# ScalarE told which table to load ahead of each norm, and shorter bursts of unread products at the transitions

## The chip, the cores and the metric

The kernel runs on one core of a Trainium2 chip. The metric is the device time of one execution in microseconds (us). An execution is made of instructions on TensorE (PE in the rows; PEld is its weight load), VectorE (DVE), ScalarE (ACT), GpSimd (POOL) and SyncE (SP), which run their own lists in order and wait for one another on semaphores.

## The reference

The program is a chain of two blocks of two layers each, in float32, on 512 tokens of width 1024. Every layer of the first block is a feed-forward net, a mixer and a second feed-forward net; a layer of the second block is a mixer and an mlp, with 256 tokens of context in its first layer. Each of them begins with this norm, and a conditioning vector gives scale, shift and gate:

```
def rms_norm(x, gain):
    y = xf * lax.rsqrt(jnp.mean(xf * xf, axis=-1, keepdims=True) + EPS)
    return (y * gain.astype(jnp.float32)).astype(x.dtype)
```

The mixer of the first block runs sliding-window attention with normed q and k (`rms_norm` per head), a linear recurrence whose output goes through a group norm, and a short convolution. That of the second block runs an mLSTM (with a norm of each head's output), a Fourier mixing and a convolution of 31 taps with a norm and SiLU behind it. After a mixer or mlp of the second block the output itself is normed before it is added to x.

## The kernel before

A token is a column: x lies transposed in SBUF as 8 tiles of 128 x 512 (`XC`). A weight comes in units of 512 KB, streamed by SyncE into 4 slots; ScalarE casts a unit to its high half (`WH`, L1012), VectorE subtracts it to get the low half (`WL`, L1601), and TensorE makes three products of each pair of tiles (high by high L469, low by high L470, high by low L471). Each engine's program is a Python function that writes the instructions out in order, so the order is by hand.

Between two stages lies a **transition**. The last eviction adds to x, ScalarE squares each tile (`residual`, L1024), VectorE adds the squares up (L1648), TensorE multiplies the sum by a matrix of ones (L508), which leaves the sum over all rows in each row of a bank. Then `rstd` makes 1/sqrt in two steps on ScalarE: Ln at L1019, Exp with scale -0.5 at L1021. VectorE multiplies x by it (L1666), ScalarE applies scale and shift (L1056) and casts (L1059), VectorE makes the low half (L1670), and TensorE can begin the next stage. While TensorE waits it runs `keep_busy` (L502): products of ones by ones into bank 7 that nobody reads, 8 ahead of the sum and 16 behind it at most transitions.

Other places with the same pair are `post_factors` (L1526, L1530, the output's norm in the second block), the attention's q and k norms, the group norm, the convolution's norm (followed by SiLU, L1408) and each `mlstm_tail` (the norm of an mLSTM head, which VectorE applies at L2271 and TensorE takes at L932), which stands between the weights' Exp of one head and the next.

Of the kernel before, what the change touches and what calls it, by code (L numbers as in the profile page):

```python
# [109 lines left out]
def build(nc, a, known):  # L110
# [336 lines left out]
    def pe_program():  # L447
# [53 lines left out]
            for _ in range(n):  # L501
                pe.matmul(bank[b][:, 0:P], ones[:], ones[:], start=True, stop=True)  # L502

        def sum_squares(tag, j, nt, b, beside=(8, 16)):

            keep_busy(7, beside[0])
            pe.wait_ge(DVE.sem, DVE.at("ss", tag, j, KD - 1))
            pe.matmul(bank[b][:, 0:nt], ones[:], SS[j], start=True, stop=True).then_inc(PE.sem, PE.tick("sumsq", tag, j))  # L508
            keep_busy(7, beside[1])
# [279 lines left out]
        def project(l):  # L789
            tag = ("mix2", l)  # L790
            if l == 0:
                sum_squares(tag, 0, T, 4)
            else:
                rounds(norm_sum(tag, 0, TC, T, 4, NORM_2[0], 7))
                keep_busy(7, 16)
            opening(ids["conv", l], HH, HL, tag, norm_sum(tag, 1, 0, TC, 5, NORM_2[1]))

            pe.wait_ge(DVE.sem, DVE.at("lo", tag, 1, KD - 1))
            stage_units(("four", l), HH, HL)
            stage_units(("gate", l), HH, HL)  # L800
            values = [value(l, i) for i in range(4)]
            for i in range(4):
                next(values[i])
                if i:
                    next(values[i - 1])
            for q, u in enumerate(ids["o", l]):
                unit(u, HH, HL)
                if q == 0:
                    next(values[3])
            unit(ids["qk", l][0], HH, HL)  # L810
            gates(l)
            stage_units(("qk", l), HH, HL, begun=1)
# [157 lines left out]
        def post_sums(tag, us, ctx):  # L970

            if ctx:
                assert us[-SLOTS] % SLOTS == 3
                pe.wait_ge(DVE.sem, DVE.at("evict", us[-SLOTS]))
            for j, (t0, nt) in enumerate(parts2(ctx)):
                sum_squares(tag, j, nt, 4 + j, (0 if j else 8, 28 if j == ctx else 0))

        def block2(l):
            ctx = l < DEPTH - 1
            project(l)  # L980
            pe.wait_ge(ACT.sem, ACT.at("evict", ids["qk", l][-1]))
            rounds(fourier(l, ctx), *(later(0 if t0 else 7, conv31_finish(l, t0, nt)) for t0, nt in parts2(ctx)))
            mlstm(l, ctx)
            finish_out(l, ctx, len(mlstm_jobs(ctx)) - 1)
            post_sums(("post_mix", l), ids["out2", l], ctx)
            tag = ("mlp", l)
            rounds(norm_sum(tag, 0, TC, T, 4, NORM_2[0], 7))
            keep_busy(7, 16)
            opening(opening_of(("mlp1", l, 0)), HH, HL, tag, norm_sum(tag, 1, 0, TC, 5, NORM_2[1]) if ctx else None)
            for c in range(4):  # L990
                stage_units(("mlp1", l, c), HH, HL, begun=0 if c else SLOTS)
                stage_units(("mlp2", l, c), GH, GL, lambda g, k: ("lo", tag, "g", 8 * c + k, g))
            if ctx:
                post_sums(("post_mlp", l), ids["mlp2", l, 3], ctx)
            else:
                sum_squares(("post_mlp", l), 0, T, 4, (8, 0))
# [10 lines left out]
    def act_program():  # L1007
# [6 lines left out]
        def w_hi(u):  # L1014
            if u not in opened:
                split_hi(u)

        def rstd(out, ps, n_mean, eps, *name):
            act.activation(out, ps, ACTF.Ln, scale=1.0 / n_mean, bias=eps).then_inc(ACT.sem, ACT.tick())  # L1019
# [44 lines left out]
        def ffn(l, which):  # L1064
# [16 lines left out]
            for c, (j0, nj) in enumerate(CHUNKS):  # L1081
                for n, u in enumerate(ids["in", l, which, c]):
# [11 lines left out]
                    if first and c == 0 and n in (8, 10):  # L1094
                        j = n // 2 - 4
                        act.wait_ge(row_in.sem, row_in.at("row2", 1))
                        act.activation(row2_sig[j].rearrange("p (k n) -> p k n", k=4), row2[j], ACTF.Sigmoid).then_inc(
                            ACT.sem, ACT.tick("row2", j))
                residual(ids["out", l, which, c], after_ffn(l, which), c == 2)
                if c == 1 and (l, which) == (DEPTH - 1, 1):  # L1100

# [17 lines left out]
        def beside_projection(l, n):  # L1119
            if n == 4:  # L1120
                for i in (6, 7):
                    act.wait_ge(DVE.sem, DVE.at("shift", l, i))
                act.activation(wad[0:64, :], wad[0:64, :], ACTF.Tanh).then_inc(ACT.sem, ACT.tick())
                act.activation(gd, gd, ACTF.Sigmoid).then_inc(ACT.sem, ACT.tick("lora_x", l))
            if n in (6, 7):
# [10 lines left out]
                    act.activation(ee[:, i, :], kk[:, i, :], ACTF.Square).then_inc(ACT.sem, ACT.tick("kk_sq", l, i))  # L1136
            if n == 9:
                act.wait_ge(DVE.sem, DVE.at("kk_floor", l, 1))
                act.activation(ee[:], ee[:], ACTF.Ln).then_inc(ACT.sem, ACT.tick())
                act.wait_ge(ACT.sem, ACT.n)  # L1140
                act.activation(ee[:], ee[:], ACTF.Exp, scale=-0.5).then_inc(ACT.sem, ACT.tick("kk_rs", l))
# [114 lines left out]
        def mix(l):  # L1256
# [19 lines left out]
            rounds(group_norm(l, 0), group_norm(l, 1))  # L1276
            if l == 0:
                sigmoid_row1(1)
            residual(us, ("ffn", l, 1), True, SLOTS - AHEAD)

# [108 lines left out]
        def conv31_finish(l, t0, nt):  # L1390
# [8 lines left out]
                    ACT.sem, ACT.tick("c31_sq", l, t0, j))  # L1399
            yield  # L1400
            yield
            act.wait_ge(PE.sem, PE.at("c31_var", l, t0))
            rstd(room[:, 0, 0:nt], bank[var][:, 0:nt], 256, eps_col, "c31_rs", l, t0)
            yield
# [11 lines left out]
        def gates(l):  # L1416
# [7 lines left out]
            for d in range(2):  # L1424
                act.activation(GM[:, d, :], MC[:, d, :], ACTF.Abs).then_inc(ACT.sem, ACT.tick("g_abs", l, d))
            yield
            for d in range(2):
                act.wait_ge(ACT.sem, ACT.at("g_abs", l, d))
                act.activation(GM[:, d, :], GM[:, d, :], ACTF.Exp, scale=-1.0).then_inc(
                    ACT.sem, ACT.tick("g_exp", l, d))  # L1430
# [6 lines left out]

        def gates_by_token(l):
            u, n = ids["o", l][-1], TT // P * 2 * MH
            act.wait_ge(PE.sem, PE.at("fs", l))  # L1440
            act.copy(GS[:].rearrange("p b d h -> p (b d h)"), bank[u % SLOTS][:, 0:n]).then_inc(ACT.sem, ACT.tick())
            act.activation(FS[:].rearrange("p b d h -> p (b d h)"), bank[u % SLOTS][:, n:2 * n], ACTF.Exp,
                           scale=-1.0).then_inc(ACT.sem, ACT.tick("evict", u))
# [60 lines left out]
            yield  # L1504

        def mlstm(l, ctx):
            act.wait_ge(ACT.sem, ACT.at("evict", ids["o", l][-1]))
            jobs2, tail = mlstm_jobs(ctx), None
            offsets(l, 0)
            for i in range(len(jobs2)):  # L1510
                rounds(*([tail] if tail else []), mlstm_main(l, i, jobs2))
                tail = mlstm_tail(l, i)
            rounds(tail)
# [66 lines left out]
        for half_ in range(2):  # L1580
            ks = slice(4 * half_, 4 * half_ + 4)
            act.dma_start(XC[:, ks, TC:TT], a["xT"][:, ks, :]).then_inc(x_in.sem, x_in.tick("x", half_, by=16))
        act.wait_ge(DVE.sem, DVE.at("eps"))
        for l in range(DEPTH):
            if l:
# [942 lines left out]
```

## Time and profile before

| what | value |
|---|---|
| median of 3 runs | 4101.11 us (4101.11, 4094.42, 4108.43) |
| the profiled execution | 4099.6 us, span 4098.3 us |
| TensorE | 3829.2 us busy, 93% of the span; mean granted clock 0.966 |
| VectorE, ScalarE | 57%, 35% |

The span is the time from the first to the last recorded instruction; the execution's own time is 1.3 us longer. An idle time of TensorE is the one to look for; an idle time elsewhere counts only if TensorE waits behind it.
### The profile page before, as it was taken

The numbers are of one execution on the slowest core, as the hardware profiler recorded it, in microseconds if no ns is written. First come the engines' busy times: TensorE is split into PE (matmuls) and PEld (weight loads), VectorE is DVE, ScalarE is ACT, GpSimd is POOL, SyncE is SP. The second block draws the span as 40 slices with busy tenths as digits, with TensorE's granted clock in tenths as the row PEclk, the third lists the DMA queues.
The fourth block names the chain that finished last, engine by engine and source line by source line (L and its number), as shares of the span: only waits on it lengthen the run. The fifth ranks groups of instructions, "written<-read, shape, count | busy, mean of one in ns | idle before, by whom it ended". The sixth has DMA issues, their size and how long they took to land.

```text
span 4098.3 us, 47231 instructions
## 1 busy us (share of the span) xinstructions
PE 3829.2 (93%) x19290; PEld 3166.8 (77%) x19290; DVE 2331.6 (57%) x3901; ACT 1454.8 (35%) x2267; POOL 86.0 (2%) x124
## 2 busy tenths in 40 slices
PE   4999988899999999889999999889999998989998
PEld 3888777678878887777788787577888887667886
DVE  5656565387766665653876567546333355655334
ACT  3322553332242225532322432635122244354223
POOL 0000000000000000000000000000000000000000
PEclk8999999899999999998999999999999999999999
DMA  6665210256646652102555222011222212202332
GB/s 225 197 192 166 81 52 1 67 164 196 192 139 196 198 164 85 52 1 62 175 180 159 62 73 72 1 38 40 62 67 62 62 42 73 72 27 67 98 98 82
DMA packets 570840, 414.25 MB, mean 101 GB/s; under 512 B 10849, under 2 KB 535393, under 8 KB 569857
## 3 DMA queue, kind: packets, MB, share of 16 engines
q1 hardware_dynamic: 531680, 269.52, 22.7%
q0 software_dynamic: 32640, 125.84, 9.1%
q10 hardware_dynamic: 6304, 15.89, 1.1%
q8 instruction: 153, 2.51, 0.3%
q14 instruction: 63, 0.51, 0.0%
HBM read 407.95 MB, written 2.10 MB: 100 GB/s over the span
## 4 chain that ended last, share of the span: by engine, by line
PE 83%; DVE 8%; ACT 6%; DMA 2%; issue 1%; ACTq 0%; DVEq 0%
PE bank L469 24%; PE bank L471 24%; PE bank L470 24%; PE bank L919 1%; PE bank L642 1%; ACT L1019 1%; PE bank L831 1%; DVE WL L1601 1%; PE bank L633 1%; PE bank L502 1%; ACT L1021 1%; PE bank L889 1%; DVE OUT L2045 1%; DVE CA L2089 1%; ACT WH L1012 1%
## 5 line engine op out<-in xcount | busy, mean ns | idle before, releaser
L469 PE MATMUL bank<-H1H,WH 128*128 128x512 f32 x1856 | 742.1, 400 | 65.0 <-DVE WL L1601 33.1
L1601 DVE TENSOR_TENSOR WL<-stage,WH 128x1024 fp32r<-128x1024 f32 (+1 forms) x518 | 623.2, 1204 | 250.5 <-ACT WH L1012 249.4
L1012 ACT CAST WH<-stage 128x1024 fp32r<-128x1024 f32 (+1 forms) x518 | 534.5, 1033 | 561.1 <-DMA stage<-in_w_mlp 250.9
L471 PE MATMUL bank<-H1H,WL 128*128 128x512 f32 x1856 | 729.4, 393 | 0.0
L470 PE MATMUL bank<-H1L,WH 128*128 128x512 f32 x1856 | 729.4, 393 | 0.0
L469 PE MATMUL bank<-HH,WH 128*128 128x512 f32 (+1 forms) x1584 | 564.2, 356 | 33.3 <-DVE HL L1670 15.1
L470 PE MATMUL bank<-HL,WH 128*128 128x512 f32 (+1 forms) x1584 | 559.9, 353 | 0.0
L471 PE MATMUL bank<-HH,WL 128*128 128x512 f32 (+1 forms) x1584 | 559.3, 353 | 0.0
L470 PE MATMUL bank<-GL,WH 128*128 128x512 f32 (+1 forms) x1472 | 545.9, 371 | 0.0
L469 PE MATMUL bank<-GH,WH 128*128 128x512 f32 (+1 forms) x1472 | 545.7, 371 | 0.0
L471 PE MATMUL bank<-GH,WL 128*128 128x512 f32 (+1 forms) x1472 | 545.5, 371 | 0.0
L469 PEld LDWEIGHTS bank<-H1H,WH 128*128 128x128 f32 x1856 | 353.0, 190 | 152.8 <-DVE WL L1601 37.2
L470 PEld LDWEIGHTS bank<-H1L,WH 128*128 128x128 f32 x1856 | 353.8, 191 | 77.2 <-issue 4.9
L471 PEld LDWEIGHTS bank<-H1H,WL 128*128 128x128 f32 x1856 | 352.9, 190 | 74.6
L469 PEld LDWEIGHTS bank<-HH,WH 128*128 128x128 f32 x1584 | 302.6, 191 | 79.1 <-DVE HL L1670 18.6
L471 PEld LDWEIGHTS bank<-HH,WL 128*128 128x128 f32 x1584 | 302.3, 191 | 41.0
L470 PEld LDWEIGHTS bank<-HL,WH 128*128 128x128 f32 x1584 | 302.9, 191 | 39.9
L469 PEld LDWEIGHTS bank<-GH,WH 128*128 128x128 f32 x1472 | 277.4, 188 | 47.6
L471 PEld LDWEIGHTS bank<-GH,WL 128*128 128x128 f32 x1472 | 277.3, 188 | 47.7
L470 PEld LDWEIGHTS bank<-GL,WH 128*128 128x128 f32 x1472 | 277.4, 188 | 47.4
L1619 DVE SCALAR_TENSOR_TENSOR ada_dump<-ada_w,XC 128x1024 bf16<-128x1024 f32 x192 | 235.2, 1225 | 10.4 <-DVE WL L1601 0.5
L1093 ACT CAST GH<-tmpf 128x512 fp32r<-128x512 f32 x88 | 54.5, 620 | 391.3 <-DVE tmpf L1739 391.3
(383 smaller groups left out, 3953.7 us busy)
## 6 DMA issues: line engine op xcount, KB each, us to landing
ada_w<-in_w_ada POOLq DMA_DIRECT2D x120, 1024.0 KB, 5.5
stage<-in_w_ffn_in SPq DMA_DIRECT2D x176, 512.0 KB, 3.9
stage<-in_w_mlp SPq DMA_DIRECT2D x128, 512.0 KB, 3.9
stage<-in_w_ffn_out SPq DMA_DIRECT2D x64, 512.0 KB, 4.1
stage<-in_w_in SPq DMA_DIRECT2D x46, 512.0 KB, 3.6
stage<-in_w_mix_in SPq DMA_DIRECT2D x40, 512.0 KB, 3.7
stage<-in_w_ffn_out SPq DMA_DIRECT2D x32, 384.0 KB, 3.4
stage<-in_w_mix_out SPq DMA_DIRECT2D x16, 512.0 KB, 5.5
```

The lines of the kernel that those rows point to most:

```text
L469: pe.matmul(out, WH[:, s, k, :], hi[:, k, t0:t0 + nt], start=first and k == ks[0], stop=False)
L470: pe.matmul(out, WH[:, s, k, :], lo[:, k, t0:t0 + nt], start=False, stop=False)
L471: m = pe.matmul(out, WL[:, s, k, :], hi[:, k, t0:t0 + nt], start=False, stop=last and k == ks[-1])
L502: pe.matmul(bank[b][:, 0:P], ones[:], ones[:], start=True, stop=True)
L633: x = pe.matmul(bank[b0][:, h * P:(h + 1) * P], L[:, h, :], Q[:, h, :], start=True, stop=True)
L642: x = pe.matmul(bank[b0][:, h * P:(h + 1) * P], Tm[:, h, :], Z[:, h, :], start=True, stop=True)
L831: m = pe.matmul(bank[4 + i + (0 if b0 else 2)][:, 0:nt], VF[b // 3][:, b % 3, 2 * x + i, :], tab[x][:, b - b0, :], start=n == 0, stop=n == ...
L889: m = pe.matmul(bank[2 + ji % 2][:, c0:c0 + nt], QK[:, 4 + h, j * P:(j + 1) * P], QK[:, h, q0:q0 + nt], start=True, stop=True)
L1012: act.copy(WH[:, s, 0:kt], stage[:, s, 0:kt]).then_inc(ACT.sem, ACT.tick("w_hi", u))
L1093: act.copy(GH[:, p, 0:T], tmpf[:, p % 2, :]).then_inc(ACT.sem, ACT.tick("hi", tag, "g", j0 + p))
L1601: v.tensor_tensor(WL[:, s, 0:kt], stage[:, s, 0:kt], WH[:, s, 0:kt].bitcast(F32), ALU.subtract).then_inc(DVE.sem, DVE.tick("w_lo", u))
L1619: v.scalar_tensor_tensor(dump, w, 1.0, row, ALU.mult, ALU.mult, accum_out=out[j][:, h:h + 1]).then_inc(DVE.sem, DVE.tick(*name))
```

## The change

A helper, `roots`, asks for one table that holds logarithm and exponential, `natural_log_exp_and_others`. It is called at the places where another table has been in use before a norm: at the start, in the last chunk of a feed-forward net ahead of its residual, in the projection of the first block's mixer, after the sigmoid that follows the group norm, ahead of the convolution's norm, in the gates and at the start of the mLSTM. One call asks for the table of Tanh and Sigmoid together. The bursts of unread products behind the sums become shorter: 16 to 9 at nine places, 28 to 16 at three.

```
-        def sum_squares(tag, j, nt, b, beside=(8, 16)):
+        def sum_squares(tag, j, nt, b, beside=(8, 9)):
...
-                keep_busy(7, 16)
+                keep_busy(7, 9)
...
-                sum_squares(tag, j, nt, 4 + j, (0 if j else 8, 28 if j == ctx else 0))
+                sum_squares(tag, j, nt, 4 + j, (0 if j else 8, 16 if j == ctx else 0))
...
+        def roots():
+            act.preload_act_table_set("natural_log_exp_and_others")
...
+                if c == 2:
+                    roots()
                 residual(ids["out", l, which, c], after_ffn(l, which), c == 2)
...
+                act.preload_act_table_set("sigmoid_and_others")
                 act.activation(wad[0:64, :], wad[0:64, :], ACTF.Tanh)
...
                 act.wait_ge(DVE.sem, DVE.at("kk_floor", l, 1))
+                roots()
                 act.activation(ee[:], ee[:], ACTF.Ln)
...
             if l == 0:
                 sigmoid_row1(1)
+                roots()
...
+            if t0 == 0:
+                roots()
             act.wait_ge(PE.sem, PE.at("c31_var", l, t0))
             rstd(room[:, 0, 0:nt], bank[var][:, 0:nt], 256, eps_col, "c31_rs", l, t0)
...
         def mlstm(l, ctx):
+            roots()
```

On ScalarE, at the first transition (from the first feed-forward net into the mixer of layer 0), the order before was this: the residual's last squares, casts of weight units, and the pair of the norm with a load each. `XC` is x, `tmpf` a scratch tile, `H1H` the high half of the normed x.

```order
L1024 ACTIVATE tmpf<-XC 128x512
L1012 CAST WH<-stage 128x1024
L1019 ACT_TABLE_LOAD
L1019 ACTIVATE tmpf<-bank,small 128x512
L1021 ACT_TABLE_LOAD
L1021 ACTIVATE tmpf<-tmpf 128x512
L1056 ACTIVATE tmpf<-tmpf,mod_55,small 128x512
L1059 CAST H1H<-tmpf 128x512
```

At the same place the changed kernel has this (lines of its text are some 4 further down: L1028 is the square, L1023 and L1025 are Ln and Exp, L1060 and L1063 scale and cast).

```order
L1028 ACTIVATE tmpf<-XC 128x512
L1012 CAST WH<-stage 128x1024
L1023 ACTIVATE tmpf<-bank,small 128x512
L1025 ACTIVATE tmpf<-tmpf 128x512
L1060 ACTIVATE tmpf<-tmpf,mod_55,small 128x512
L1063 CAST H1H<-tmpf 128x512
```

Both loads are gone from between the sum and the norm. Their one successor stands 18 rows earlier on ScalarE, between the last cast of the net's hidden tiles (`GH`) and the residual's first square:

```order
L1097 CAST GH<-tmpf 128x512
L1020 ACT_TABLE_LOAD
L1012 CAST WH<-stage 128x768
L1028 ACTIVATE tmpf<-XC 128x512
L1012 CAST WH<-stage 128x768
```

Over the whole program ScalarE has 119 loads before and 34 after. On TensorE the count of rows in the program is the same; at the transitions this is the difference (each row one matmul, so many in a row):

```order
 L502 MATMUL bank<-ones 128x128 x8
 L508 MATMUL bank<-tmpf,ones 128x512
-L502 MATMUL bank<-ones 128x128 x16
+L502 MATMUL bank<-ones 128x128 x9
 L469 MATMUL bank<-H1H,WH 128x512
```

Nothing changes its place there; seven products that are not read are left out.

## Rows read from the trace of the kernel before

**Rows 1.** The page's first part: busy time by engine, share of span, instructions.
```profile
PE 3829.2 (93%) x19290; PEld 3166.8 (77%) x19290; DVE 2331.6 (57%) x3901; ACT 1454.8 (35%) x2267; POOL 86.0 (2%) x124
```
**Rows 2.** The chain that ended last: shares of the span by engine, line.
```profile
PE 83%; DVE 8%; ACT 6%; DMA 2%; issue 1%; ACTq 0%; DVEq 0%
PE bank L469 24%; PE bank L471 24%; PE bank L470 24%; PE bank L919 1%; PE bank L642 1%; ACT L1019 1%; PE bank L831 1%; DVE WL L1601 1%; PE bank L633 1%; PE bank L502 1%; ACT L1021 1%; PE bank L889 1%; DVE OUT L2045 1%; DVE CA L2089 1%; ACT WH L1012 1%
```
**Rows 3.** ScalarE groups: line, operation xcount | busy us, mean ns | idle.
```profile
L1019 ACT ACT_TABLE_LOAD x40 | 51.3, 1283 | 0.7
L1021 ACT ACT_TABLE_LOAD x40 | 51.3, 1283 | 0.7
...
L1530 ACT ACT_TABLE_LOAD x4 | 5.1, 1283 | 0.1
```
**Rows 4.** Timeline, first transition: start, us, engine, line, operation, [idle <-releaser].
```profile
429.24 1.12 PE L508 MATMUL bank<-tmpf,ones 128*128 128x512 f32 x2 [0.45 <-DVE tmpf L1648]
429.41 1.28 ACT L1019 ACT_TABLE_LOAD   x1
...
430.20 3.73 PE L502 MATMUL bank<-ones 128*128 128x128 f32 x32
...
430.71 0.69 ACT L1019 ACTIVATE tmpf<-bank,small 128x512 f32<-128x512 f32 x1
431.41 1.28 ACT L1021 ACT_TABLE_LOAD   x1
...
433.37 1.42 DVE L1666 TENSOR_TENSOR tmpf<-XC,tmpf 128x512 f32<-128x512 f32 x2 [2.43 <-ACT tmpf L1021]
...
436.43 0.75 PE L469 MATMUL bank<-H1H,WH 128*128 128x512 f32 x1 [2.49 <-DVE H1L L1670]
```
**Rows 5.** Ten us each: busy time and count by engine, then granted clock, DMA.
```profile
430.00:440.00 10.00, 7.51 (x41) 6.10 (x40) 6.23 (x8) 8.46 (x12) 0.00 (x0) 0.83 0.00 1
1940.00:1950.00 10.00, 7.06 (x53) 6.18 (x52) 5.49 (x10) 8.18 (x10) 0.00 (x0) 1.00 0.18 52
2670.00:2680.00 10.00, 4.58 (x13) 3.33 (x13) 4.68 (x18) 6.82 (x15) 0.00 (x0) 0.55 0.00 0
```
**Rows 6.** Timeline, a norm of the 256 context tokens.
```profile
2348.90 0.89 DVE L1666 TENSOR_TENSOR norm_c<-XC,norm_c 128x256 f32<-128x256 f32 x2 [3.09 <-ACT norm_c L1021]
```
**Rows 7.** Timeline, after the first mixer of the second block.
```profile
2767.88 6.41 PE L502 MATMUL bank<-ones 128*128 128x128 f32 x56
...
2770.68 0.75 DVE L2045 SCALAR_TENSOR_TENSOR OUT<-OUT,small,tmpf 128x512 f32<-128x512 f32 x1 [2.74 <-ACT tmpf L1530]
...
2777.35 1.48 PE L773 MATMUL bank<-norm_x,ones 128*128 128x512 f32 x2 [3.05 <-DVE norm_x L1653]
...
2791.32 1.42 DVE L1666 TENSOR_TENSOR norm_x<-XC,norm_x 128x512 f32<-128x512 f32 x2
```
**Rows 8.** Timeline, the same norm before the last mlp.
```profile
3724.70 1.42 DVE L1666 TENSOR_TENSOR norm_x<-XC,norm_x 128x512 f32<-128x512 f32 x2 [3.07 <-ACT norm_x L1021]
```
**Rows 9.** Timeline, attention of the first layer.
```profile
577.38 0.75 DVE L1759 SCALAR_TENSOR_TENSOR PJ<-PJ,cols,att_s 128x512 f32<-128x512 f32 x1 [4.85 <-ACT att_s L1021]
...
578.27 2.08 PE L577 MATMUL bank<-kdup,PJ 64*128 64x256 f32 x8 [2.90 <-DVE PJ L1759]
```
**Rows 10.** Timeline, two tails of the first mLSTM.
```profile
2648.54 1.66 PE L919 MATMUL bank<-VN,WT 128*128 128x129 f32 x6 [0.93 <-DVE WT L2234]
...
2674.28 1.11 PE L932 MATMUL bank<-const,YT 128*128 128x128 f32 x4 [7.12 <-DVE YT L2271]
```
**Rows 11.** Timeline, convolution of 31 taps, second block, first layer.
```profile
2548.51 2.08 PE L831 MATMUL bank<-DFT_cos,VFa 128*128 128x512 f32 x2 [5.67 <-ACT VFb L1375]
...
2574.09 3.75 PE L874 MATMUL bank<-MC,const 4*128 4x512 f32 x4 [3.58 <-ACT CT L1021]
```
**Rows 12.** Timeline, the program's start.
```profile
30.89 1.23 DVE L1619 SCALAR_TENSOR_TENSOR ada_dump<-ada_w,row 128x1024 bf16<-128x1024 f32 x1 [2.53 <-ACT tmpf L1021]
```
**Rows 13.** Timeline, after the group norm of the first layer.
```profile
785.55 0.80 PE L469 MATMUL bank<-H1H,WH 128*128 128x512 f32 x1 [4.63 <-DVE WL L1601]
```

More of the change, by code:

```diff
@@ L502, in keep_busy, with sum_squares @@
                 pe.matmul(bank[b][:, 0:P], ones[:], ones[:], start=True, stop=True)
-        def sum_squares(tag, j, nt, b, beside=(8, 16)):
+        def sum_squares(tag, j, nt, b, beside=(8, 9)):
             keep_busy(7, beside[0])
@@ L794, in project @@
                 rounds(norm_sum(tag, 0, TC, T, 4, NORM_2[0], 7))
-                keep_busy(7, 16)
+                keep_busy(7, 9)
             opening(ids["conv", l], HH, HL, tag, norm_sum(tag, 1, 0, TC, 5, NORM_2[1]))
@@ L975, in post_sums @@
             for j, (t0, nt) in enumerate(parts2(ctx)):
-                sum_squares(tag, j, nt, 4 + j, (0 if j else 8, 28 if j == ctx else 0))
+                sum_squares(tag, j, nt, 4 + j, (0 if j else 8, 16 if j == ctx else 0))
         def block2(l):
@@ L987, in block2 @@
             rounds(norm_sum(tag, 0, TC, T, 4, NORM_2[0], 7))
-            keep_busy(7, 16)
+            keep_busy(7, 9)
             opening(opening_of(("mlp1", l, 0)), HH, HL, tag, norm_sum(tag, 1, 0, TC, 5, NORM_2[1]) if ctx else None)
@@ L1016, in w_hi, with roots @@
                 split_hi(u)
+        def roots():
+            act.preload_act_table_set("natural_log_exp_and_others")
         def rstd(out, ps, n_mean, eps, *name):
@@ L1098, in ffn @@
                             ACT.sem, ACT.tick("row2", j))
+                if c == 2:
+                    roots()
                 residual(ids["out", l, which, c], after_ffn(l, which), c == 2)
@@ L1122, in beside_projection @@
                     act.wait_ge(DVE.sem, DVE.at("shift", l, i))
+                act.preload_act_table_set("sigmoid_and_others")
                 act.activation(wad[0:64, :], wad[0:64, :], ACTF.Tanh).then_inc(ACT.sem, ACT.tick())
@@ L1138, in beside_projection @@
                 act.wait_ge(DVE.sem, DVE.at("kk_floor", l, 1))
+                roots()
                 act.activation(ee[:], ee[:], ACTF.Ln).then_inc(ACT.sem, ACT.tick())
@@ L1278, in mix @@
                 sigmoid_row1(1)
+                roots()
             residual(us, ("ffn", l, 1), True, SLOTS - AHEAD)
@@ L1401, in conv31_finish @@
             yield
+            if t0 == 0:
+                roots()
             act.wait_ge(PE.sem, PE.at("c31_var", l, t0))
@@ L1426, in gates @@
             yield
+            roots()
             for d in range(2):
@@ L1439, in gates_by_token @@
             u, n = ids["o", l][-1], TT // P * 2 * MH
+            roots()
             act.wait_ge(PE.sem, PE.at("fs", l))
@@ L1506, in mlstm @@
         def mlstm(l, ctx):
+            roots()
             act.wait_ge(ACT.sem, ACT.at("evict", ids["o", l][-1]))
@@ L1582, in act_program @@
             act.dma_start(XC[:, ks, TC:TT], a["xT"][:, ks, :]).then_inc(x_in.sem, x_in.tick("x", half_, by=16))
+        roots()
         act.wait_ge(DVE.sem, DVE.at("eps"))
```

## The prediction

> **What bounds the kernel now.** I read the page's first part first: TensorE is busy 93% of the span, VectorE 57%, ScalarE 35% [rows 1]. So a ScalarE instruction is worth something only where TensorE stands idle behind it. The chain that ended last says how much that can be: three quarters of it is the three product lines, and ScalarE's two norm lines, L1019 and L1021, have 1% each [rows 2]. Shares rounded to 1% are 0.5 to 1.5% of 4098.3 us, so the two together are 41 to 123 us, Ln and Exp themselves included. The groups by line then give the price of a load: 40 loads at each of the two lines and 4 at L1530, every one 1283 ns, with next to no idle time ahead of it [rows 3]. The load is a fixed price; the question at each place is who waits for it.
>
> The timeline of the first transition answers for the commonest place [rows 4]. The sum's product begins at 429.24 and ends at 430.36. The first load began at 429.41, beside it, and ends at 430.69, so Ln starts at 430.71. Ln ends at 431.40, the second load takes until 432.69, Exp follows, VectorE has been idle for 2.43 us when it gets Exp's result at 433.37, and TensorE 2.49 us when it begins the next stage at 436.43. The second load lies wholly on this chain; of the first only what sticks out behind the sum.
>
> **The change part by part.** It takes 85 of 119 loads away; 85 x 1.283 = 109 us is what ScalarE saves, and most of that is beside other work. By place, from the rows:
>
> *Six transitions of this form* (into both mixers of the first block, the three feed-forward nets after the first, and the first mixer of the second block). Ln could start at the sum's end with a hand-over of 0.04, at 430.40 instead of 430.71: 0.31. The second load: 1.28. 6 x 1.59 = 9.5 us.
>
> *Three norms of context tokens.* VectorE waits 3.09 us for Exp and has nothing else [rows 6]. 3 x 1.28 = 3.8.
>
> *Four norms of an output* (L1526, L1530). VectorE waits 2.74 for Exp, the load inside it [rows 7]. 4 x 1.28 = 5.1; the last of them is at the very end of the program.
>
> *Norms ahead of an mlp and of the last mixer.* Ahead of the last mlp VectorE waits 3.07 [rows 8]: 1.3. At the other two it has no wait at all when it multiplies by the norm, since it is still adding up the context tokens (the last row of [rows 7]): 0.
>
> *Attention, two layers.* VectorE waits 4.85 for Exp, and TensorE 2.90 for VectorE [rows 9]. Both loads, 2.57, fit into TensorE's idle time: 5.1. What comes after would be 0.3 late.
>
> *The norm of the convolution, first layer.* TensorE waits 5.67 for an eviction of ScalarE queued behind two loads, and later 3.58 for a tile queued behind one [rows 11]: 2.57 + 1.28 = 3.9. SiLU's own load behind the norm stays.
>
> *mLSTM.* In six places (three in each layer) TensorE stands 0.93 or a little more for weights whose Exp on ScalarE is queued behind a tail's loads (the first row of [rows 10]); I give back the whole wait: 6 x 0.93 = 5.6. Two tails of the first layer are waited for directly (7.12 us of idle in the row shown, the second counted like it): 2 x 2.57 = 5.1. Together 10.7.
>
> *Start.* VectorE waits 2.53 for the first norm [rows 12], two loads inside; it then goes on without a pause and everything behind shifts: 2.6, bounds 0 and 2.6.
>
> *After the group norm, two layers.* Its loads lie beside TensorE's products. But the fetch of the conditioning weights that VectorE releases there goes out together with the weight units, TensorE then stands 4.63 us for the first unit [rows 13], and with the loads gone that fetch leaves 2.6 earlier. I take 1 us in each layer: 2, bounds 0 and 5.1 (twice two loads).
>
> Sum: 9.5 + 3.8 + 5.1 + 1.3 + 5.1 + 3.9 + 10.7 + 2.6 + 2 = 44.0 us.
>
> *Loads that are added.* A load now stands in a feed-forward net's last chunk, ahead of the residual, where ScalarE is otherwise waiting for VectorE; behind it are a cast and the squares. ScalarE is 35% busy [rows 1], so I cost it at nothing. Were that cover gone it would be 1.28 at each of four nets, 5 us. The same holds of the ones in the gates and the mLSTM's start, among ScalarE's own copies.
>
> *Shorter bursts.* Nobody reads the products, so their number costs TensorE nothing in itself; what could cost is the clock. Before: the 32 rows take 3.73 us, 0.117 each, and end at 433.93; the gap to the first real product is 2.49 [rows 4]. After: 18 rows end at 430.20 + 2.1 = 432.3, and the real product comes 1.59 earlier, at 434.84: a gap of 2.5. The load's time goes out of the burst, not out of the gap, so I cost it at nothing here. After an output's norm the burst of 56 rows takes 6.41 and the gap is 3.05 [rows 7]; with 32 rows (3.7 us) and everything behind 1.28 earlier the gap is 4.5. How much a fall costs is to be read from two stretches: behind the first transition the granted clock of 10 us is 0.83, behind another of the same form it is 1.00 [rows 5]. So a gap of 2.5 us sometimes brings the lower level and sometimes not, and where it does, the stretch loses 0.17 x 10 = 1.7 us. Bounds for the twelve shorter bursts: 12 x 1.7 = 20 us lost, if all were at the full level before and fall now; or, since some lie lower already, some 5 us gained. I take 0, since the gap at the commonest place doesn't change.
>
> The profiled execution took 4099.6 us, so 4099.6 - 44.0 = 4055.6. It lies 1.5 under the median of the three runs; I say 4056.
>
> **Rivals.** *Less comes through.* VectorE is next in line at the start, in the convolution and in the mLSTM, where it has lists of small work (it makes the weights TensorE takes there [rows 10]); if these keep TensorE as long as ScalarE did, 2.6 + 3.9 + 10.7 + 2 = 19.2 us of the gain go: 4075. For it: TensorE waits there for VectorE in name. Against: VectorE itself waits for ScalarE in most of these rows.
>
> *More comes through.* In the stages of small products the clock is low: 0.55 in the stretch of mLSTM tails [rows 5], with TensorE idle 7.12 in one go [rows 10]. With these gaps shorter, the full level may come back there. The lines L919, L642, L831, L633 and L889 have about 1% of the chain each [rows 2], 205 us; at 0.55 they lose up to 92 us to the clock. If a seventh of that returns, it is 13 us: 4042. Against: there are many other gaps there, which no load makes.
>
> *Slower.* After each of the twelve shorter bursts TensorE drops to 1.2 GHz and stays there for long. To end slower than before it has to lose 44.0 / 12 = 3.7 us each time, 7.4 us at half rate; with 9 us, 12 x 4.5 = 54: 4109. For it: the gaps after an output's norm grow by half. Against: the stretch with a fall loses 1.7, no more, and the next stage is dense. "TensorE: Matmul & The Clock Gate" of the Trainium skill, section "HAM oscillation — how this bites in real kernels", speaks for this rival: idle stretches between bursts put the array back to half rate, and every burst pays for warming up again. By that rule the bursts should not be cut; the trace agrees that a fall occurs [rows 5] and prices it.
>
> *The loads come with a pause behind them.* If each of about 27 loads that lie wholly on the path were followed by a pause as long as itself, 27 x 1.28 = 35 more would go: 4021. Against: the first load ends at 430.69 and Ln starts at 430.71 [rows 4]. "ScalarE: Activation LUTs" of the Trainium skill, section "What ACT_TABLE_LOAD costs", states such a pause, a drain of about 1380 ns behind a load of 1283 ns; the trace has the load to the nanosecond and no drain.
>
> *The change doesn't do what it says*: the hints fit no place and loads come back. The order of instructions has 34 of them and none in a norm, so that this would need a reload that no list shows: 4100.
>
> **How the numbers follow.** Forecast 0.55 (own range 4043 to 4067: 12 us to each side, the group norm's, the start's and half of the clock's bounds); less 0.19; more 0.20; slower 0.03; the pause 0.01; no effect 0.02. The range that leaves out 2 in 10 goes from 4035, past the case of more, to 4079, past that of less; the 20 us that the clock can cost at most lie inside it. A measurement of this kernel can tell a difference from none at about 0.3%, 12 us. The forecast and the cases of less, more and the pause lie further down than that, no effect lies within it, and a part of "less" reaches it: faster 0.93, same 0.04, slower 0.03.
>
> **What would show it.** Right: no table load between a sum and its norm; Ln within 0.1 us of the sum's end; VectorE's wait for Exp at a transition 1.6 shorter (0.85 instead of 2.43); the output norms' and context norms' waits 1.3 shorter; TensorE's waits of 0.93 in the mLSTM gone; the gap ahead of a stage's first product still about 2.5; clock rows behind the transitions between 0.83 and 1.00. Wrong: gaps at transitions that grew, a granted clock well under 0.83 in the 10 us behind them, or TensorE's waits in mLSTM, convolution and attention as long as before with VectorE as the releaser.

## The result, and the profile after

| kernel | median, us | runs | ratio to before (95% interval) |
|---|---|---|---|
| before | 4097.76 | 4092.79 to 4108.43 (4) | |
| changed | 4036.92 | 4032.89 to 4043.84 (4) | 0.9843 (0.9829 to 0.9857) |

By the ratio the change makes the kernel faster by 1.57%, 64 us (59 to 70 by its interval); the two medians of the table alone differ by 61. The forecast was 44 us and 4056: its direction held, and its size was a third too small. The time lies below the forecast's own range (4043 to 4067) and 2 us inside the wide one (4035 to 4079). It came nearest to the rival "more comes through" (4042).

The page's first part and the chain that ended last, of the changed kernel (busy time, share and count by engine; then the chain's shares by engine and line):

```profile
PE 3784.3 (94%) x19092; PEld 3125.3 (78%) x19092; DVE 2331.3 (58%) x3901; ACT 1346.3 (33%) x2182; POOL 86.2 (2%) x124
...
PE 84%; DVE 9%; ACT 4%; DMA 2%; issue 1%; DVEq 0%; ACTq 0%
PE bank L469 25%; PE bank L471 24%; PE bank L470 24%; PE bank L919 1%; DVE WL L1616 1%; PE bank L642 1%; PE bank L831 1%; PE bank L633 1%; DVE OUT L2060 1%; PE bank L889 1%; DVE XC L2062 1%; DVE CA L2104 1%; PE bank L502 1%; DVE ada_dump L1634 1%; DVE WT L2249 1%
```

ScalarE has 108 us less work than in [rows 1] (85 loads), and its two norm lines have left the list of [rows 2]. But TensorE's busy time went down too, by 45 us. The 99 unread products that are left out (198 rows of 0.117 us) are 23 of these; the other 22 are matmuls that became shorter, with a mean granted clock of 0.974 against 0.966.

Groups of loads on ScalarE (line, operation xcount | busy us, mean ns | idle): 15 of the helper's line and 19 elsewhere, of which one group is shown. Against [rows 3], none is left at a norm's Ln or Exp.

```profile
L1020 ACT ACT_TABLE_LOAD x15 | 19.2, 1283 | 0.3
...
L1419 ACT ACT_TABLE_LOAD x3 | 3.8, 1283 | 0.1
```

The first transition, the answer to [rows 4] (start, us, engine, line, operation, tiles, xcount, [idle before <-releaser]):

```profile
427.56 1.13 PE L508 MATMUL bank<-tmpf,ones 128*128 128x512 f32 x2 [0.44 <-DVE tmpf L1663]
...
428.53 2.17 PE L502 MATMUL bank<-ones 128*128 128x128 f32 x18
...
428.73 0.69 ACT L1023 ACTIVATE tmpf<-bank,small 128x512 f32<-128x512 f32 x1 [1.01 <-PE bank L508]
429.45 0.63 ACT L1025 ACTIVATE tmpf<-tmpf 128x512 f32<-128x512 f32 x1
430.11 1.42 DVE L1681 TENSOR_TENSOR tmpf<-XC,tmpf 128x512 f32<-128x512 f32 x2 [0.85 <-ACT tmpf L1025]
...
433.17 0.47 PE L469 MATMUL bank<-H1H,WH 128*128 128x512 f32 x1 [2.47 <-DVE H1L L1685]
```

The sum ends at 428.69 and Ln starts 0.04 later. VectorE's wait fell from 2.43 to 0.85, and the gap ahead of the next stage is 2.47, as it was: the time went out of the burst.

The other waits of [rows 6 to 11] and [rows 13], in the same columns and in the program's order (attention; the first unit after the group norm; context norm; convolution, twice; a weight and a tail of the mLSTM; an output's norm with its burst and gap; the last mlp):

```profile
571.04 0.75 DVE L1774 SCALAR_TENSOR_TENSOR PJ<-PJ,cols,att_s 128x512 f32<-128x512 f32 x1 [2.14 <-ACT att_s L1025]
...
571.94 1.14 PE L577 MATMUL bank<-kdup,PJ 64*128 64x256 f32 x8 [1.28 <-DVE PJ L1774]
...
775.30 0.50 PE L469 MATMUL bank<-H1H,WH 128*128 128x512 f32 x1 [2.88 <-DVE WL L1616]
...
2313.94 0.89 DVE L1681 TENSOR_TENSOR norm_c<-XC,norm_c 128x256 f32<-128x256 f32 x2 [1.75 <-ACT norm_c L1025]
...
2509.33 1.27 PE L831 MATMUL bank<-DFT_cos,VFa 128*128 128x512 f32 x2 [2.98 <-ACT VFb L1384]
...
2533.26 2.95 PE L874 MATMUL bank<-MC,const 4*128 4x512 f32 x4 [2.31 <-ACT CT L1025]
...
2601.69 0.94 PE L919 MATMUL bank<-VN,WT 128*128 128x129 f32 x6
...
2625.79 1.11 PE L932 MATMUL bank<-const,YT 128*128 128x128 f32 x4 [4.56 <-DVE YT L2286]
...
2717.45 3.73 PE L502 MATMUL bank<-ones 128*128 128x128 f32 x32
...
2718.82 0.75 DVE L2060 SCALAR_TENSOR_TENSOR OUT<-OUT,small,tmpf 128x512 f32<-128x512 f32 x1 [1.32 <-ACT tmpf L1544]
...
2725.49 2.08 PE L773 MATMUL bank<-norm_x,ones 128*128 128x512 f32 x2 [4.31 <-DVE norm_x L1668]
...
3659.29 1.42 DVE L1681 TENSOR_TENSOR norm_x<-XC,norm_x 128x512 f32<-128x512 f32 x2 [1.36 <-ACT norm_x L1025]
```

TensorE's 5.67 and 3.58 in the convolution became 2.98 and 2.31, its 0.93 in the mLSTM disappeared, its 7.12 at a tail became 4.56, VectorE's 3.09, 2.74 and 3.07 became 1.75, 1.32 and 1.36. Each lost about what its loads took; only the last of them, ahead of the last mlp, lost 1.7 where 1.3 was forecast, as much as a transition's. After the group norm TensorE's 4.63 became 2.88, 1.75 where 1 was forecast. In attention VectorE's 4.85 became 2.14, which is both loads. TensorE's own wait, 2.90, became 1.28, only 1.6 less: its eight products ahead of it (L642) take 1.06 us where they took 1.91, so that it begins to wait earlier.

So the waits behave as forecast, and the surplus must come beside them. Both kernels issue the same 3901 VectorE instructions in the same order, so that the two traces can be laid over each other instruction by instruction and the saving read off for each stretch. Four stretches of the kernel before, and below them the same stretches of the changed one (us, then busy time and count of PE, PEld, DVE, ACT, POOL; then the granted clock, DMA share, GB/s): projection and attention of the first layer, the recurrence's state in the second layer, the mLSTM of the first and of the second layer.

```profile
436.54:640.84 204.30, 186.12 (x1050) 150.96 (x1050) 124.66 (x237) 102.96 (x181) 0.00 (x0) 0.96 0.19 55
1801.09:1895.60 94.51, 85.48 (x556) 69.05 (x554) 26.99 (x74) 16.99 (x32) 0.00 (x0) 0.78 0.00 1
2580.52:2766.54 186.02, 157.79 (x851) 124.73 (x849) 97.53 (x286) 92.06 (x202) 0.00 (x0) 0.92 0.08 22
3600.01:3700.13 100.12, 89.29 (x430) 68.56 (x428) 58.28 (x147) 50.27 (x101) 0.00 (x0) 0.95 0.14 38
```

```profile
433.28:630.63 197.35, 179.71 (x1050) 145.76 (x1050) 124.49 (x237) 88.71 (x170) 0.00 (x0) 1.00 0.20 57
1782.57:1868.04 85.47, 76.24 (x550) 60.72 (x549) 27.00 (x75) 14.43 (x31) 0.00 (x0) 0.88 0.00 1
2538.78:2716.11 177.33, 156.43 (x851) 124.45 (x849) 97.44 (x286) 76.80 (x189) 0.00 (x0) 0.94 0.08 23
3544.43:3637.72 93.29, 87.01 (x440) 66.70 (x438) 58.25 (x148) 42.50 (x94) 0.00 (x0) 1.00 0.14 41
```

In the attention's stretch 7.0 us are saved with the same 1050 matmuls; TensorE's idle time hardly moves in sum (204.30 - 186.12 = 18.2 before, 17.6 after), its busy time falls by 6.4 us, at a clock of 1.00 instead of 0.96. The chain that ended last shows where. 2.7 us of it are the two loads ahead of VectorE's multiplication (L1759, now L1774). The products that follow on the chain also take less time (start, us, what; two of the kernel before, then the same two of the changed one):

```profile
578.27 2.08 PE bank L577 x8
...
581.50 1.71 PE bank L633 x8
```

```profile
571.94 1.14 PE bank L577 x8
...
573.72 0.89 PE bank L633 x8
```

From the start of L577 to VectorE's eviction behind these products (L1900, now L1915) it is 8.1 us before and 5.8 after; a few us further on, L642 and L601 take 4.6 and 3.1. The loads' wait and these two make 6.5 of the 7.0. In the recurrence's state 9.0 us are saved, all of it busy time, at 0.88 instead of 0.78; no load stood there before except the group norm's, in its last 7 us. In the first mLSTM it is idle time, 28.2 to 20.9, as forecast. In the second, idle time falls from 10.8 to 6.3 and the clock rises from 0.95 to 1.00 (the trace before lacks ten of the 440 matmuls there, some 2 us of what looks idle).

### The profile page after: what moved, and what is told of

The parts are those of the page before. It is cut to its first block, busy times and chain, and to the rows that moved or that the text cites. A ratio compares the mean times of both kernels' runs of the same rounds, so it can differ in the third digit from the quotient of the medians.

```text
span 4031.6 us, 46750 instructions
## 1 busy us (share of the span) xinstructions
PE 3784.3 (94%) x19092; PEld 3125.3 (78%) x19092; DVE 2331.3 (58%) x3901; ACT 1346.3 (33%) x2182; POOL 86.2 (2%) x124
## 3 DMA queue, kind: packets, MB, share of 16 engines
q8 instruction: 152, 2.49, 0.2%
## 4 chain that ended last, share of the span: by engine, by line
PE 84%; DVE 9%; ACT 4%; DMA 2%; issue 1%; DVEq 0%; ACTq 0%
PE bank L469 25%; PE bank L471 24%; PE bank L470 24%; PE bank L919 1%; DVE WL L1616 1%; PE bank L642 1%; PE bank L831 1%; PE bank L633 1%; DVE OUT L2060 1%; PE bank L889 1%; DVE XC L2062 1%; DVE CA L2104 1%; PE bank L502 1%; DVE ada_dump L1634 1%; DVE WT L2249 1%
## 5 line engine op out<-in xcount | busy, mean ns | idle before, releaser
L1634 DVE SCALAR_TENSOR_TENSOR ada_dump<-ada_w,XC 128x1024 bf16<-128x1024 f32 x192 | 235.2, 1225 | 10.4 <-DVE WL L1616 0.5
```

The source lines that it names most:

```text
L1634: v.scalar_tensor_tensor(dump, w, 1.0, row, ALU.mult, ALU.mult, accum_out=out[j][:, h:h + 1]).then_inc(DVE.sem, DVE.tick(*name))
```

## The experiments

Two theories at first. **Theory 1**: the norms between stages give what was forecast; the mixers, which run small products, give more, because with the loads' waits TensorE's lower clock goes too. **Theory 2**: the shorter bursts are themselves worth the surplus. A third, added to it: the surplus is chance of the profiled run.

**Table hints alone, twice.** The changed kernel with the bursts of before:

```
-        def sum_squares(tag, j, nt, b, beside=(8, 9)):
+        def sum_squares(tag, j, nt, b, beside=(8, 16)):
...
-                keep_busy(7, 9)
+                keep_busy(7, 16)
...
-  (0 if j else 8, 16 if j == ctx else 0))
+  (0 if j else 8, 28 if j == ctx else 0))
```

> The changed kernel with the bursts of unread products as long as before (16 and 28): the table hints alone. Theory 1 (the part of the gain beyond the forecast's 44 us comes from TensorE's clock and from waits in the stages of small products, and the shorter bursts are worth nothing): 4037 us, within 8. Theory 2 (the shorter bursts are themselves worth the missing 18 us): 4055. If the shorter bursts cost clock behind the transitions, as one rival had it, this run is faster than 4037, by 5 to 20.

> The table hints with the long bursts once more, on the same chip as the changed kernel and the next one. By the first comparison (4026 against 4037 and 4039 in two other calls) 11 to 13 us faster than the changed kernel. By the stages of the profiles, the falls of the clock behind the transitions (gap 0.9 against 2.5 us) are worth 4 to 6 us and the rest was the recurrence's state, whose clock differs between executions of one kernel: 4 to 6 us faster.

Measured: 4025.97 (ratio 0.9809, 0.9796 to 0.9821), and on another chip 4032.51 (0.9821, 0.9800 to 0.9842) beside the changed kernel's 4039.50. The hints alone are worth 70 to 76 us; the shorter bursts take some of it back. Theory 2 is out. (The runs of e13 overlap those of the changed kernel on that chip; over all runs, below, the two are apart.) The first product behind a transition in this kernel (here the first mixer of the second block):

```profile
2290.42 0.47 PE L469 MATMUL bank<-HH,WH 128*128 128x512 f32 x1 [0.91 <-DVE HL L1685]
```

The gap ahead of it is 0.91 us instead of 2.48.

**Shorter bursts alone.** The kernel before with `beside=(8, 9)`, `keep_busy(7, 9)` and 16 for 28:

> The kernel before with the shorter bursts (9 and 16) and all of its 119 table loads. Theory 1: the time of before, 4098, within 8, or up to 20 slower where a longer gap ahead of the next stage's first product brings the lower clock. Theory 2: 4080.

Measured: 4107.63, ratio 1.0014 (1.0005 to 1.0022): slower by 5 to 6 us. The gap at the first transition, in the same columns:

```profile
436.73 0.47 PE L469 MATMUL bank<-H1H,WH 128*128 128x512 f32 x1 [4.06 <-DVE H1L L1670]
```

It is 4.06 instead of 2.49 there, and the clock falls behind every one of the twelve shortened bursts, where before it fell behind eight of these. So the forecast's "nothing" held only because the hints shortened the wait by as much as the burst; against the hints with the old bursts it is a loss.

**The changed kernel as it is, twice more.**

> The changed kernel as it is, on the same chip as the others, for the difference. 4037, within 6. If its time on this chip is nearer 4055, the surplus over the forecast was luck of its first runs.

> The changed kernel once more, for the difference to its two neighbours on the same chip: 4038 us, within 6.

Measured: 4038.94 (0.9848, 0.9835 to 0.9861) and 4039.50 (0.9843, 0.9824 to 0.9863). The gain is no chance of its first runs. Over all its runs the changed kernel has a median of 4038.7 in 13 runs and the hints alone 4028.7 in 8; the bursts cost about 10 us.

**Loads put back, first try.** Two loads back in `rstd`, at the norms inside the mixers (e3) or at those between stages (e4, and in `post_factors` likewise):

```
         def rstd(out, ps, n_mean, eps, *name):
+            again = name[0] != "rstd"    # e4: ==
+            if again:
+                act.preload_act_table_set("natural_log")
             act.activation(out, ps, ACTF.Ln, ...)
+            if again:
+                roots()
             act.wait_ge(ACT.sem, ACT.n)
```

> The changed kernel with two loads put back at every norm inside a mixer (attention's q and k, group norm, convolution, mLSTM heads), one ahead of Ln and one ahead of Exp; the norms between stages stay without. The aligned traces put 23 us of the 65 on the transitions, start, context and output norms, and 43 on the mixers, of which I had forecast 22. Theory 1 (the mixers' whole 43 us hangs on their loads): 4037 + 43 = 4080. Theory 3 (only the forecast's 22 hang on the loads there, the rest is a clock that happened to stand well in the profiled run): 4059.

> The changed kernel with two loads put back at every norm between stages (transitions, context tokens, mlp, start, output norms); the mixers stay without. Theory 1 and the forecast agree on these: 22 us, 4037 + 22 = 4059, within 5. If the two groups are not additive (the clock in the mixers depends on when they begin), it differs from that by more than 8.

Measured: 4090.86 (0.9966, 0.9954 to 0.9978) and 4074.16 (0.9928, 0.9915 to 0.9941): 54 and 37 us given back, more than the whole gain together. The first transition of e4 says why:

```profile
428.75 1.13 PE L508 MATMUL bank<-tmpf,ones 128*128 128x512 f32 x2 [0.45 <-DVE tmpf L1670]
...
429.90 1.28 ACT L1025 ACT_TABLE_LOAD   x1 [1.00 <-PE bank L508]
431.19 0.69 ACT L1026 ACTIVATE tmpf<-bank,small 128x512 f32<-128x512 f32 x1
```

The load waits for TensorE's sum, 1.00 us after the engine had become free, and Ln starts at 431.19. Where the compiler had put the load [rows 4], it ran beside the sum. A hint written behind the wait takes the wait upon itself. So these two runs overstate what the loads cost before.

**Loads put back ahead of the wait.** The same with the first load ahead of `wait_ge(PE.sem, ...)`, here at the norms between stages (e6); e5 has it at the norms of the mixers:

```
+            first_load("rstd")           # preload "natural_log"
             act.wait_ge(PE.sem, PE.at("sumsq", tag, j))
             rstd(buf[2], bank[b][:, 0:nt], D, eps_col, "rstd", tag, j)
```

> The changed kernel with two loads put back at every norm inside a mixer, this time the first ahead of the wait for TensorE's sum, where the kernel before had it (in the first try of this it stood behind the wait and began only when the sum was there). Theory 1 (43 us of the gain hang on the mixers' loads, 22 of it by waits and the rest by the clock that the shorter gaps bring): 4080, and less than the first try's 4090.9. Theory 3 (only 22 hang on them): 4059. The granted clock of the whole run: theory 1 about 0.966, theory 3 about 0.972.

> The same for the norms between stages: two loads back, the first ahead of the wait. In the first try each transition was 0.98 us longer than even before the change, by the load behind the wait; 13 norms x 0.98 = 12.7 us, so 4074.2 - 12.7 = 4061 by theory 1 and the forecast (22 us). If the shorter gap between stages is worth more than its loads, 4070.

Measured: mixers 4087.53 (0.9958, 0.9945 to 0.9971), 49 us given back; between stages 4067.77 (0.9912, 0.9899 to 0.9925), 29 given back. For the mixers theory 1 had 43 and the forecast 22. For the norms between stages both had 22: a little more came, because with the short bursts and the loads in place the gap at the first transition is 4.05 us again. The two add up to 78, more than the 64 of the change: with one group's loads in place the other's are worth less, or e5 sets the mixers back further than they were (next). The two also put back 88 loads, three more than the change took away.

**The mixers one by one.** The same edit for attention's q and k norms alone (e9), the mLSTM heads' (e10), the group norm's and the convolution's (e11):

> The changed kernel (4038 in 8 runs) with two loads back at the ten q and k norms of the attention alone, the first ahead of the wait. The forecast's waits: 5.1, 4043. Theory 1 (waits and the clock that goes with them, by the stages of the run with all mixers' loads back: about 6 in the projection and attention of the first layer, 3 to 6 in the second): 4047 to 4055.

> The same with two loads back at the mLSTM heads' norms alone. The forecast's waits: 10.7, 4049. Theory 1 (13 us in the first layer's heads and 8 in the second's, by the same stages): 4059.

> The same with two loads back at the group norm and the convolution's norm alone. The forecast's waits: 3.9 and 2, 4044. Theory 1 (6 in the first layer's convolution, up to 3 in the second's, nothing at the group norm): 4047. If the three single runs add up to less than the 49 us of all mixers' loads together by more than 8, one group's gaps change the clock of the other's stages.

Measured: 4047.94 (0.9869, 0.9854 to 0.9884), 4056.72 (0.9889, 0.9872 to 0.9906), 4056.61 (0.9884, 0.9866 to 0.9902): 9, 18 and 18 us given back; with 45 together they come near the 49 of e5. The stretches show what comes back. The attention's, of e9:

```profile
432.99:636.41 203.42, 182.91 (x1050) 148.50 (x1050) 124.67 (x237) 101.81 (x180) 0.00 (x0) 0.98 0.19 55
```

With its loads the stretch is at 203.4 us again (204.3 before, 197.4 without), the clock at 0.98, and TensorE's idle time at 20.5. Of the 6.1 us that come back, 2.9 are idle time and 3.2 busy time: with the loads the idle time does grow. That the kernel before has only 18.2 is because its stretch begins behind a fall of the clock, whose slower products fill part of the waits; with that fall removed and all loads in place (e12, below) it has 19.9. The two products of the chain, with the loads back:

```profile
574.53 1.56 PE bank L577 x8
...
577.24 1.56 PE bank L633 x8
```

The two mLSTMs', of e10:

```profile
2543.96:2734.82 190.86, 163.35 (x851) 128.82 (x849) 97.47 (x285) 91.56 (x201) 0.00 (x0) 0.89 0.08 21
3565.06:3666.07 101.01, 90.18 (x430) 69.10 (x428) 58.27 (x148) 49.65 (x100) 0.00 (x0) 0.93 0.13 38
```

The second mLSTM is at 101.0 with a clock of 0.93 (100.1 and 0.95 before; 93.3 and 1.00 without): its surplus belongs to its loads. One of the waits there shows how. TensorE waits for a head's weights behind a tail, and then makes the head's products (L919); of the kernel before, the changed one, and e10, the same head in the same columns:

```profile
3620.88 1.50 PE L919 MATMUL bank<-VN,WT 128*128 128x129 f32 x6 [0.95 <-DVE WT L2234]
```

```profile
3565.71 0.94 PE L919 MATMUL bank<-VN,WT 128*128 128x129 f32 x6
```

```profile
3566.82 1.66 PE L919 MATMUL bank<-VN,WT 128*128 128x129 f32 x6 [0.94 <-DVE WT L2262]
```

With the loads there is a wait of 0.95, and the products behind it take 1.50 us instead of 0.94; the next pair (L889) takes 1.91 before, 1.02 in the changed kernel and 1.79 in e10. The wait costs 0.95 and the clock behind it 1.4, and these products are on the chain. The first mLSTM is at 190.9, 5 us above before, at 0.89 instead of 0.92; to that extent the put-back loads aren't those of before, and 18 is too much by about that. Of e11's 18 us its own stretches hold 11; its four runs spread from 4046.59 (the profiled one) to 4063.21, and what spreads in this kernel is the recurrence, which the next run is about.

**More unread products in the recurrence's state.** On the hints with the long bursts:

```
             if c:
-                keep_busy(3, 8)
+                keep_busy(3, 16)
```

> Table hints with the long bursts (the kernel that took 4026), and 16 instead of 8 unread products ahead of each step of the recurrence's state but the first, where TensorE is mostly at the lower level. Theory 1 says that the clock in these stages is worth something: if the products raise it, up to 17 us faster than 4026 (55 us of low clock in the two stages, half of it, less the products' own time); if idle time there is not what holds the clock down, slower by their own time, 6 steps of 8 x 0.12 to 0.25 us each, 6 to 12 us: 4032 to 4038.

Measured: 4032.86 (0.9829, 0.9817 to 0.9842), slower than the 4026 it starts from by what the products take, though not clear of that kernel's second result, 4032.51. No gain shows. What this stage's clock does is seen in the changed kernel's own second profile, the same stretch as the second row of the fence of the changed kernel above:

```profile
1783.39:1875.93 92.54, 83.53 (x550) 67.19 (x549) 26.98 (x75) 14.42 (x31) 0.00 (x0) 0.80 0.00 1
```

The same code takes 92.5 us at 0.80 where the first profile had 85.5 at 0.88. In the first layer the same stage had 0.77 in the first profile and 0.88 in those of e1, e9 and e10, which have the same instructions there. So the stage differs from execution to execution, by up to 10 us, and no edit here was shown to control it.

**Longer bursts in the kernel before.** `beside=(8, 23)`, `keep_busy(7, 23)`, 40 for 28, all 119 loads in place:

> The kernel before, all table loads in place, with longer bursts of unread products: 23 instead of 16, 40 instead of 28. At the six transitions the gap ahead of the next stage's first product falls from 2.49 to 0.9 us. If that gap alone decides on the clock behind a transition, most of the nine falls seen there go away: up to 9 x 1.7 = 15 us faster than before, 4087. If the clock there has other reasons (the table loads, the norm's own waits), the time of before, 4101.

Measured: 4102.76, ratio 0.9999 (0.9988 to 1.0010): nothing. Yet the gap went from 2.49 to 0.94, and the clock no longer falls behind any transition; the 10 us of [rows 5] at 0.83 are now:

```profile
430.00:440.00 10.00, 7.97 (x56) 6.73 (x55) 6.36 (x10) 8.46 (x11) 0.00 (x0) 1.00 0.05 15
```

Where did the gain go? The first and the second weight tile's products behind the transition, in the timeline:

```profile
436.85 0.47 PE L469 MATMUL bank<-H1H,WH 128*128 128x512 f32 x1 [0.94 <-DVE H1L L1670]
...
439.56 0.50 PE L469 MATMUL bank<-H1H,WH 128*128 128x512 f32 x1 [1.09 <-DVE H1L L1670]
```

and the second tile's in the kernel before, whose first is the last row of [rows 4]:

```profile
439.15 0.29 PEld L469 LDWEIGHTS bank<-H1H,WH 128*128 128x128 f32 x1 [0.55 <-DVE H1L L1670]
```

(PEld is the weight load ahead of a matmul.) From the first tile to the second it is 2.71 us at full clock and 2.72 at half clock: at full clock TensorE waits 1.09 us for VectorE's low half, at half clock its weight load 0.55. The first products of this stage are paced by the norm, and most of the lower clock hides in that wait: laid over each other, the two traces are 0.3 us apart behind this transition.

That doesn't hold at every transition. Ahead of the mlp in the second block's first layer TensorE goes on without such a wait, and the time is lost: VectorE's wait ahead of the next sum of squares of the context tokens, which comes behind those products, is in the kernel before and with the longer bursts

```profile
2813.82 0.43 DVE L1653 TENSOR_TENSOR norm_c<-norm_c 128x256 f32<-128x256 f32 x1 [3.15 <-ACT norm_c L1039]
```

```profile
2816.42 0.43 DVE L1653 TENSOR_TENSOR norm_c<-norm_c 128x256 f32<-128x256 f32 x1 [1.52 <-ACT norm_c L1039]
```

There, and ahead of the last mixer, the fall costs 1.6 us, about the 1.7 that I had taken for every fall. Over all transitions the profiled run of e12 gains some 5 us against the profile of before. It loses as much elsewhere, most of it in the recurrence's state (94.5 and 98.5 us in the second layer), where the edit changes nothing; over its eleven runs no gain is left.

**Bursts fitted to the gaps.** Table hints with 19, 36 and 27 (19 ahead of the last mlp):

> The table hints with bursts fitted to the gaps that were left at 0.9, 1.6 and 2.7 us: 19 behind the sums, 36 behind an output's norm, 27 ahead of the first mlp and the last mixer. Only one fall of the clock was left behind a transition with 16 and 28, so at most 2 us faster than that kernel; slower by 1 us a place where the bursts now reach past the norm.

Measured: 4026.15 (0.9810, 0.9794 to 0.9826), the same as the hints with 16 and 28 on their first chip, and 13 us faster than the changed kernel on the same chip. Between the two lengths of burst the runs don't tell.

## Why the prediction was right in direction and short in size

The savings by stretch, from three profiles of the changed kernel against three with the loads of before (before, e2, e12), laid over each other by VectorE's instructions; each is the mean of three:

| stretch | forecast | measured |
|---|---|---|
| norms between stages, context, outputs, start | 22.3 | 22.9 |
| projection, attention and inverses, two layers | 5.1 | 10.4 |
| group norm and first units after it | 2 | 5.3 |
| convolution and Fourier | 3.9 | 7.1 |
| mLSTM | 10.7 | 15.8 |
| recurrence's state | 0 | 7.9 (layer 1: -2.7 to 8.1; layer 2: 3.3 to 10.4) |

The sum, 69, is 5 more than the ratio has; the three profiled runs of the changed kernel lie on the fast side of its runs.

*Norms between stages*: right in sum and in nearly every step. Ln 0.04 behind the sum, VectorE's wait 0.85, the gap 2.5, the output norms' gap 4.3 where 4.5 was forecast, and no gain where VectorE was still adding up the context tokens. The start gave 1.0 to 2.1 instead of 2.6, the last mlp's norm 1.6 instead of 1.3.

*Convolution and mLSTM*: the waits were right (2.7 and 1.3; 0.93; 2.56), the stretches gave more. The second mLSTM shows it cleanly: 2.8 forecast, 6.8 measured, all of which comes back with its loads (e10). There the forecast counted three waits and left out what becomes of the clock when they go: behind one of them, 1.4 us on top of 0.95.

*Attention*: the loads' 2.57 came through in full (2.7 on the chain). The stage gave twice the forecast because the products behind that wait got faster as well, by some 3.8 us on the chain in the first layer; with the loads back most of both returns (e9).

*The failed step* is that the sum has no term for the clock in the mixers. Its only term for the clock, "I take 0", is about the bursts at the transitions; attention and mLSTM stand in it with TensorE's waits alone. The runs showed that there a load's wait is paid twice: by its length, and by the lower clock of the products behind it, which are on the chain themselves. The first layer's attention gave 7.0 us where 2.6 were forecast, the second mLSTM 6.8 where 2.8 were. With only their loads put back, 6.1 of the one return (203.4 us at a clock of 0.98, e9) and all of the other (101.0 at 0.93, e10). That was in the forecast as a rival, with the right place ("In the stages of small products the clock is low"), but at 0.20 and with "there are many other gaps there, which no load makes" against it. Its price, 13 us from "a seventh", was a guess, so that its nearness to the result is in part luck.

The rule of the Trainium skill that I weighed ("TensorE: Matmul & The Clock Gate", "HAM oscillation — how this bites in real kernels") I used against the change only, for the bursts that were cut; it spoke as much for it, for the idle stretches that the loads made. The runs bear out both: 5 to 6 us lost by the bursts alone (e2), and the clock of the second mLSTM at 1.00 without the loads and at 0.93 with them (e10).

*The recurrence's state* has 7.9 of the some 25 us by which the table's stretches exceed the forecast, and the loads aren't shown to be its cause. Its clock differs between executions of one kernel by nearly as much (85.5 and 92.5 us), and in the first layer one of the three profiles is even slower than before. That part of the surplus stays open, and some of it may be luck of the three profiled runs.

*The shorter bursts*: costing them at nothing was right against the kernel before, since the gap stayed at 2.47, and the wrong comparison. Beside the hints they forgo about 10 us. The rival "slower" had a fall behind each of twelve bursts lasting 9 us; they fall, and e2 loses 5 to 6 us in all, with four falls more than before.

*The pause behind a load* doesn't exist here: in e4 the load ends at 431.18 and Ln starts at 431.19. Nor is there one ahead of a load: the forty at Ln have 0.7 us of idle time ahead of them in all [rows 3].

Open is where all of the bursts' 10 us are lost: the falls behind transitions gave some 5 us in e12's trace and nothing in its median, and the stretches locate about 5 (the group norm's and the output norms' surroundings). It may be that with the hints less of the norm's wait is left to hide them; that is argued, not shown. Nor was it tried to raise the clock in attention or mLSTM with the loads in place, so that the split between a wait's own time and the clock's is read from the rows and not from a run.

## What to carry to other kernels

Price a removed wait twice: by the idle time of TensorE that goes, and by the clock of the stretch around it; where the granted clock of a stage of small products is below 1, the second can be as large as the first. A fall of the clock costs only where the products behind it don't wait for something else anyway, so look at what paces them before buying it off. And when a stall in front of a burst of unread products goes, leave the burst as long as it was and measure the shortening by itself.

## What the runs showed of the hardware that was not expected

- A table load behind a semaphore wait starts only when the wait is over: 1.00 us idle and 1.28 of load between the sum and Ln (e4), where the load ahead of the wait ran beside the sum.
- The recurrence's state has a granted clock of 0.77 or 0.88 with the same instructions in the first layer (changed kernel; e1, e9, e10), and in the second layer 0.88 or 0.80 and a stretch of 85.5 or 92.5 us in two executions of one kernel.
- With the clock at the full level for the 10 us behind every transition, the kernel before is no faster (0.9999, 0.9988 to 1.0010): a fall costs 0.3 us where the products wait for the norm anyway and 1.6 where they don't.
- In the attention's stretch the loads on ScalarE are worth 6 to 7 us. Put back alone (e9), they bring TensorE 2.9 us of idle time and 3.2 of busy time with the same 1050 matmuls.
